# Expert picks moved from the attention stages to the sample stage, with a third buffer for the key pages

**Trace summary.** How to read it: one execution, slowest core, us unless ns; L and a number is a source line. 1 busy time by engine, 2 the same in 40 slices (tenths; PEclk the granted TensorE clock), 3 DMA queues, 4 the chain that set the end, 5 groups by cost and what they waited for, 6 DMA issues and landing times. The chain is left out here.

```text
span 3771.4 us, 32008 instructions
## 1 busy us (share of the span) xinstructions
PE 3160.7 (84%) x10192; PEld 1840.4 (49%) x10192; DVE 2609.9 (69%) x5466; ACT 761.1 (20%) x1798; POOL 1241.9 (33%) x1030
## 2 busy tenths in 40 slices
PE   8798388789782978766998656999999999999995
PEld 4486244355351534422554355555555555555553
DVE  2313776887698646811768995788878888788886
ACT  1101122442212213500222145111111111111112
POOL 0001433334333222200433364444444443434342
PEclk9799689679995987677999778999999999999997
DMA  4234568679944573553996039999999999999996
GB/s 146 88 135 139 222 226 309 263 280 400 369 155 166 182 280 143 200 179 119 377 375 239 28 74 234 379 411 414 413 416 403 411 415 416 414 415 410 411 411 254
DMA packets 328715, 1067.37 MB, mean 283 GB/s; under 512 B 127442, under 2 KB 154722, under 8 KB 242146
## 3 DMA queue, kind: packets, MB, share of 16 engines
q0 software_dynamic: 95728, 687.91, 45.9%
q1 hardware_dynamic: 227426, 368.98, 27.6%
q10 hardware_dynamic: 5392, 8.42, 0.6%
HBM read 1015.95 MB, written 49.27 MB: 282 GB/s over the span
## 5 line engine op out<-in xcount | busy, mean ns | idle before, releaser
L260 POOL DMA_INDIRECT lk_rows<-in_expert_uv,lk_ids x640 | 960.2, 1500 | 1802.8 <-DVE lk_sums L301 1705.0
L270 DVE SCALAR_TENSOR_TENSOR lk_rows<-lk_rows,lk_z_rows 128x1024 f32<-128x1024 f32 x648 | 778.1, 1220 | 271.9 <-DMA lk_rows<-in_expert_uv,lk_ids 214.5
L301 DVE SCALAR_TENSOR_TENSOR lk_sums<-lk_rows,lk_weights,lk_sums 128x1024 f32<-128x1024 f32 x647 | 829.7, 1282 | 37.9 <-DVE lk_sums L301 0.9
L2111 PE MATMUL ps<-ex_a,ex_v 128*128 128x384 f32 x2048 | 678.2, 490 | 45.1 <-DVE accT L2146 29.0
L2098 PE MATMUL ps<-zT_C,ex_u 128*128 128x384 f32 x2048 | 669.6, 488 | 28.8 <-DMA ex_u<-in_expert_uT 26.6
L2111 PEld LDWEIGHTS ps<-ex_a,ex_v 128*128 128x128 f32 x2048 | 389.2, 191 | 329.1 <-DVE accT L2146 45.0
L2098 PEld LDWEIGHTS ps<-zT_C,ex_u 128*128 128x128 f32 x2048 | 389.4, 191 | 303.7 <-DMA ex_u<-in_expert_uT 26.8
L278 ACT ACTIVATE lk_weights<-lk_weights 128x2 f32<-128x2 f32 x324 | 65.9, 203 | 1617.7 <-DVE lk_rows L270 1617.4
L2146 DVE TENSOR_TENSOR accT<-accT,ps 128x384 f32<-128x384 f32 x248 | 126.9, 546 | 86.1 <-PE ps L2111 85.9
L283 ACT ACTIVATE lk_weights<-lk_weights,lk_gates 128x1 f32<-128x1 f32 x640 | 153.5, 286 | 10.5
L2008 PE MATMUL ps<-ga_onehot_i,ga_onehot_j 128*128 128x128 f32 x768 | 99.4, 289 | 22.3 <-ACT ga_stage L2019 7.7
(11 more groups left out here) (579 smaller groups left out, 3891.5 us busy)
## 6 DMA issues: line engine op xcount, KB each, us to landing
ex_u<-in_expert_uT SPq DMA_DIRECT2D x128, 512.0 KB, 15.3
ex_v<-in_expert_v SPq DMA_DIRECT2D x128, 512.0 KB, 12.9
gate_scratch<-ga_stage SPq DMA_DIRECT2D x6, 4096.0 KB, 23.1
ex_gates<-gate_scratch SPq DMA_DIRECT2D x128, 192.0 KB, 9.4
w_merge_A<-in_w_merge SPq DMA_DIRECT2D x8, 1792.0 KB, 7.3
w_merge_B<-in_w_merge SPq DMA_DIRECT2D x8, 1792.0 KB, 10.9
w_merge_C<-in_w_merge SPq DMA_DIRECT2D x8, 1792.0 KB, 11.2
lk_rows<-in_expert_uv,lk_ids POOLq DMA_INDIRECT x640, 11.1
```

What stands on the lines that cost most here:

```text
L260: pool.indirect_dma_start(out=self.slot[:, s, :], out_offset=None, in_=self.a["expert_uv"], in_offset=bass.IndirectOffsetOnAxis(ap=index, ...
L270: self.nc.vector.scalar_tensor_tensor(out=u, in0=u, scalar=1.0, in1=self.z[:, t % 2, :], op0=ALU.mult, op1=ALU.mult, accum_out=self.w[:, t ...
L301: self.nc.vector.scalar_tensor_tensor(out=total, in0=v, scalar=w, in1=total, op0=ALU.mult, op1=ALU.add).then_inc(self.added, 1)
L2111: last = nc.tensor.matmul(ps[:, HB + m % FB, 0:DENSE], V[:, s, m * P:(m + 1) * P], A[:, s, :], start=(c == 0), stop=(c == GC - 1))
```

**Timings so far.**

- median of 3 runs: 3770.83 us
- span of the profiled execution: 3771.4 us
- TensorE busy: 3160.7 us (84%)
- VectorE busy: 2609.9 us (69%)
- ScalarE busy: 761.1 us (20%)
- GpSimd busy: 1241.9 us (33%)
- moved: 1067.37 MB, mean 283 GB/s

**Reference program.**

```python
z = rms_norm(x, g_mix)
rq, rk, rv, aq, ak, av, ga, gb = jnp.split(z @ w_in, IN_SPLITS, axis=-1)
r_out, r_state = retention(rq, rk, rv, log_decay)          # 4 heads, state 128 x 256
a = softmax(q1 k1) - lam * softmax(q2 k2)                  # differential attention, 4 heads
a_out = rms_norm(a @ av, g_subln) * (1.0 - lam_init)
m = sigmoid(ga) * (r_out @ w_br_ret) + sigmoid(gb) * (a_out @ w_br_att)
h = x + m @ w_out
z2 = rms_norm(h, g_ffn)
# channel mixer: 8 heads, each picks 16 of 16,384 one-neuron experts
u = jnp.take(expert_u, ids, axis=0)
act = gelu(einsum('thkd,td->thk', u, z2)) * gate
v = jnp.take(expert_v, ids, axis=0)
y = rms_norm(h + einsum('thk,thkd->td', act, v), g_final)
```

**Modification.** The attention stages of B and C no longer do a batch beside each step (24 batches, 48 picks, in all). The sample stage does 23 batches (46 picks): two ahead of each of the 8 samples' state updates and seven ahead of the sum over the value pages. Its key pages get three buffers instead of two. One batch more is thereby left to the expert stage.

```diff
--- before.py
+++ after.py
@@ -380,9 +380,9 @@
             norm_phase(nc, a, ps, ident, mem, p, lam, ahead, lookup)
             retention_phase(nc, a, ps, ident, mem, p, state, rows_s, ahead, lookup)
             attention_projection(nc, a, ps, ident, mem, p, kT_dram, rows_s, ahead, lookup)
-            attention_phase(nc, a, ps, ident, mem, p, lam, ahead if p is not C else None, lookup)
+            attention_phase(nc, a, ps, ident, mem, p, lam, ahead if p is not C else None)
             if p is C:
-                sample_phase(nc, a, ps, ident, mem, p, rows_s, lam)
+                sample_phase(nc, a, ps, ident, mem, p, rows_s, lam, look)
             merge_phase(nc, a, ps, mem, p, ahead, p is C, lookup)
             residual_phase(nc, a, ps, ident, mem, p, ahead, h_dram, z_dram, lookup)
             following = None if p is C else parts[p.index + 1]
@@ -906,7 +906,7 @@
                 keep(M, M % 2, NS, s_aqk[:, :].rearrange("p (g d) -> p g d", d=ADQ), s_av[:, :])
 
 
-def attention_phase(nc, a, ps, ident, mem, half, lam, ahead, look):
+def attention_phase(nc, a, ps, ident, mem, half, lam, ahead):
 
     KT, VA = half.KT, half.VA
 
@@ -951,11 +951,6 @@
             if ahead:
                 for k in range(2):
                     ahead.load_merge(sp, half, k)
-
-        @block.gpsimd
-        def _(pool):
-            if look:
-                look.on_pool(pool, N)
 
         @block.tensor
         def _(pe):
@@ -1055,8 +1050,6 @@
                     maximum(s + 1, 1)
                 if t > first and h == 2:
                     square_tile(t - first - 1)
-                if look:
-                    look.on_dve(dve)
             square_tile(M - 1)
             dve.wait_ge(squares, 2 * M)
             nc.vector.tensor_scalar(st[:, 1, :, :], st[:, 0, :, :], 1.0 / ADV, SUB_EPS, ALU.mult,
@@ -1111,19 +1104,19 @@
                     exps(s + 1, 1)
                 if t > first and h == 1:
                     keep_out(t - first - 1)
-                if look:
-                    look.on_act(act)
             keep_out(M - 1)
             act.wait_ge(mean, 1)
             nc.scalar.activation(st[:, 2, :, :], st[:, 1, :, :], ACT.Sqrt).then_inc(root, 1)
 
 
-def sample_phase(nc, a, ps, ident, mem, half, rows_s, lam):
+def sample_phase(nc, a, ps, ident, mem, half, rows_s, lam, look):
 
 
 
     J = NS * RH
     R = 2 * J
+    BESIDE_STATES, BESIDE_VALUES = 2, 7
+    KR = 3
     with Scope(nc) as ctx:
         def sb(n, shape, dt=F32):
             return mem.place("sa_" + n, shape, half.sample, dt=dt)
@@ -1143,7 +1136,7 @@
         st = sb("st", [R, 8])
         qb = sb("att_q_padded", [P, J * R])
         kT = sb("att_kT", [P, AH, NS])
-        kpg = sb("key_pages", [P, 2, NPAGE, AH, PAGE])
+        kpg = sb("key_pages", [P, KR, NPAGE, AH, PAGE])
         vpg = sb("value_pages", [P, 2, NPAGE, AH * ADV])
         sc = sb("scores", [R, PAST + 1])
         pr = sb("probs", [R, PAST + 1])
@@ -1157,7 +1150,7 @@
         pt = sb("page_table", [1, NS * NPAGE], I32)
         s_tab, s_pt = sem("tables_loaded"), sem("page_table_loaded")
         s_state, state_used, stored = ([sem(f"state_{n}{u}") for u in range(2)] for n in ("loaded", "used", "stored"))
-        k_in = [sem(f"key_pages{u}") for u in range(2)]
+        k_in = [sem(f"key_pages{u}") for u in range(KR)]
         v_in = [sem(f"value_pages{u}") for u in range(2)]
         zeroed, q_turned, q_kept = sem("padding_zeroed"), sem("q_turned"), sem("q_kept")
         kv_ready, state_new = sem("outer_products"), sem("state_new")
@@ -1195,12 +1188,12 @@
                 return sp.value_load(pt[0:1, b * NPAGE + pg:b * NPAGE + pg + 1], min_val=0, max_val=POOL - 1)
 
             def keys(b):
-                if b >= 2:
-                    sp.wait_ge(s_used, b - 1)
+                if b >= KR:
+                    sp.wait_ge(s_used, b - KR + 1)
                 for pg in range(NPAGE):
-                    sp.dma_start(kpg[:, b % 2, pg, :, :],
+                    sp.dma_start(kpg[:, b % KR, pg, :, :],
                                  a["cache_kT"][ds(page(b, pg), 1)].rearrange("o p h n -> p (o h) n")
-                                 ).then_inc(k_in[b % 2], 16)
+                                 ).then_inc(k_in[b % KR], 16)
 
             def values(b):
                 if b >= 2:
@@ -1222,10 +1215,12 @@
             nc.gpsimd.memset(qz[:, :], 0.0).then_inc(zeroed, 1)
             nc.gpsimd.memset(qb[:, :], 0.0).then_inc(zeroed, 1)
             nc.gpsimd.memset(pz[:, :, :], 0.0).then_inc(zeroed, 1)
+            look.on_pool(pool, BESIDE_STATES * NS + BESIDE_VALUES)
 
         @block.scalar
         def _(act):
             for b in range(NS):
+                look.on_act(act, BESIDE_STATES)
                 act.wait_ge(state_new, b + 1)
                 act.dma_start(a["o_ret_s"][b].rearrange("h k v -> k h v"), state[:, b % 2, :, :]
                               ).then_inc(stored[b % 2], 16)
@@ -1237,6 +1232,7 @@
             act.wait_ge(maxed, 1)
             nc.scalar.activation(pr[:, :], sc[:, :], ACT.Exp, bias=st[:, 5:6], scale=SC,
                                  accum_out=st[:, 6:7]).then_inc(exped, 1)
+            look.on_act(act, BESIDE_VALUES)
             act.wait_ge(a_mean, 1)
             nc.scalar.activation(ost[:, 2, :], ost[:, 1, :], ACT.Sqrt).then_inc(a_root, 1)
             for u in range(2):
@@ -1271,10 +1267,10 @@
                                             km[:, b % 2, h * RDK:(h + 1) * RDK], s_rv[:, h * RDV:(h + 1) * RDV],
                                             start=True, stop=True)
                 last.then_inc(kv_ready, 1)
-                pe.wait_ge(k_in[b % 2], 16 * NPAGE * (b // 2 + 1))
+                pe.wait_ge(k_in[b % KR], 16 * NPAGE * (b // KR + 1))
                 for h in range(AH):
                     j = b * AH + h
-                    last = nc.tensor.matmul(ps[0:R, 5, :], qb[:, j * R:(j + 1) * R], kpg[:, b % 2, :, h, :],
+                    last = nc.tensor.matmul(ps[0:R, 5, :], qb[:, j * R:(j + 1) * R], kpg[:, b % KR, :, h, :],
                                             start=(j == 0), stop=(j == J - 1))
                 last.then_inc(s_used, 1)
                 if b:
@@ -1340,6 +1336,7 @@
                                       ps[rows, 1, 0:J].rearrange(by_head, b=NS))
             nc.vector.tensor_copy(kT[:, :, :], ps[:, 2, 0:J].rearrange("p (h b) -> p h b", b=NS)).then_inc(q_kept, 1)
             for b in range(NS):
+                look.on_dve(dve, BESIDE_STATES)
                 dve.wait_ge(s_state[b % 2], 16 * (b // 2 + 1))
                 dve.wait_ge(kv_ready, b + 1)
                 if b + 2 < NS:
@@ -1381,6 +1378,7 @@
             last.then_inc(p_kept, 1)
             dve.wait_ge(self_turned, 1)
             nc.vector.tensor_copy(pnT[:, :], ps[0:NS, 1, 0:R]).then_inc(p_kept, 1)
+            look.on_dve(dve, BESIDE_VALUES)
             dve.wait_ge(summed, 1)
             nc.vector.scalar_tensor_tensor(
                 out=o2[:, :, :], in0=ps[0:R, 3, :].rearrange("p (h e) -> p h e", h=AH), scalar=st[:, 5:6],
```

**After the run.** Slower: a run takes 0.89% more time than it did.

The changed kernel took 3806.43 us (median of 4 runs, 3790.57 to 3810.17) against 3769.26 us before (median of 4): a ratio of 1.0089, 95% interval 1.0068 to 1.0111. It is 37 us slower by the medians, and 35.6 us slower in the profiled executions (spans of 3807.0 and 3771.4 us).

What follows compares the result with a forecast made beforehand. It took VectorE to bound the kernel where the change takes picks out; 3771 - 58 (attention) + 33 (sample stage) + 5 (expert stage) = 3751 us. It predicted 3750 us, between 3710 and 3790.

Steps and rivals of the forecast that it cites:

- That VectorE bounds both attention stages, and about 58 us come back there (26 in B, 32 in C): Attention stages of B and C: VectorE bounds them; without picks they take 78 and 106 us, about 58 us back.
- That 46 picks fit between the waits of the sample stage as far as VectorE goes: Sample stage: 46 picks, 115 us of VectorE work, fit between its waits; stage 184 us, VectorE busy for 25.
- That pages would land 3 to 4 us later per sample, 33 us for the stage: Sample stage: key pages land 3 to 4 us later per sample behind the gathers, value pages likewise, adding 33 us.
- That the third key buffer does not help: Sample stage: third key buffer does not cut TensorE's waits of 5.6 to 5.7 us; state load stands ahead of keys.
- That one batch more costs the expert stage 5 us: Expert stage, full in TensorE and DMA: two picks more, 2 MB at 412 GB/s, cost 5 us.
- The way named for a slower end: Clock stays 0.5 to 0.64, attention gives only 35 us, sample stage grows 55: 3796 us; chance of slower 0.21.

**Why the prediction was wrong.**

The change was forecast to gain 20 us and it lost 37 us. The main cause of the loss: the gathers of the moved picks share the DMA engines with the state, key and value loads on which the sample stage waits one after the other, and these loads land late. Key pages took 8.2 us from issue to landing instead of 3.3, value pages 10.8 instead of 3.1, states 11.2 instead of 4.0; TensorE's waits for key and value pages grew by 79.4 us, and the stage by 78 us. With the same vector work but gathers of 8 rows instead of 128, the stage took 191 us instead of 261, and the whole kernel 3737.2 us, 0.8% faster than before the change; with no picks beside the stage at all, it took 179 us.

*That VectorE bounds both attention stages, and about 58 us come back there (26 in B, 32 in C): right in kind, too much for B.* The end of C's attention came 50.4 us earlier, 18.8 of it from B and 31.6 from C; in five other runs with the same attention code it came 51.1 to 62.6 us earlier. B went to TensorE's own time (77.0 us busy in 82) at a granted clock of 0.50, the lower level of 1.2 GHz, although TensorE had hardly an idle moment. C's clock, a mean of the two levels, rose from 0.64 to 0.73.

*That 46 picks fit between the waits of the sample stage as far as VectorE goes: right for the most part.* With all of this vector work but hardly any gathered data the stage took 191 us, 12 us more than with no picks. With the vector work cut to 64 columns, but all gathers, it still took 242 us and the kernel 3784.07 us.

*That pages would land 3 to 4 us later per sample, 33 us for the stage: this step failed.* The mechanism was named, but its term in the sum was too small by more than half: the stage grew by 78.4 us. The waits for keys grew by 60.0 us (about 22 us at the third sample, about 7.2 us at each of the five behind it) and the waits for values by 19.4 us. The 33 us were small even by their own words, since 3 to 4 us for the keys and as much for the values of 8 samples make 48 to 64 us. The forecast leaned on a mean: the 71 MB of the stage need 172 us at 412 GB/s, less than its length. But the demand comes in bursts. VectorE frees four slots in a row, four gathers of 1 MB go out, and the next sample's loads are asked for right behind them. For the next 10 us or so the DMA engines are full, and later they idle. The DMA view from 1612 to 1626 us, around the end of a burst, shows packets and MB of the gathers' queue (q0) and of SyncE's (q1):

```profile
q0 software_dynamic: 435, 3.10, 55.7%
q1 hardware_dynamic: 1104, 1.57, 31.2%
```

1.57 MB of state and keys pass together with 3.10 MB of gathers: 4.68 MB, 11.4 us at 412 GB/s, of which the loads alone would need 3.8 us. The difference, 7.6 us, is an estimate of what a sample pays. It comes out near the 7.2 us by which TensorE's wait for key pages grew at each of the last five samples, and from the third sample on the samples came 20 to 24 us apart instead of 14 to 17. Once the chain stopped altogether: from 1578 to 1606 us TensorE worked for 0.38 us, while data moved at 415 GB/s.

```profile
1578.00:1606.00 28.00, 0.38 (x2) 0.29 (x2) 18.25 (x30) 2.05 (x9) 8.63 (x6) 0.52 1.03 415
```

There the third sample's state load was held until 1585 us, because its buffer was still being stored: the store of the first sample's state took 17.0 us to land beside the gathers, where such a store took 4.4 us (median) before. The load itself then took 15.2 us more. SyncE's waits in the stage show both holds, for the state's readers on TensorE and for the store, and none for a key buffer:

```profile
SPq L1185 <- PE ps L1256: 85.2, 5, 18.9
...
SPq L1184 <- DMA o_ret_s<-sa_state: 18.1, 2, 17.6
```

How the loads lose their time beside gathers is seen from 1616 to 1620 us, while gathers and the state load asked for at 1613 us are under way:

```profile
q0 software_dynamic: 185, 1.38, 84.7%
q1 hardware_dynamic: 224, 0.23, 18.3%
```

The two queues pass packets nearly one for one, but a packet of the gathers has 7.5 KB here and one of the state load 1.0 KB, so the gathers move six times the bytes. The Trainium skill, "DMA: Bandwidth & Descriptors", section "Queues, rings and completion order", says that each DMA engine takes turns between queues packet by packet and finishes a whole packet before it switches. The trace agrees (185 packets against 224), if the profile's packets are those that the page means, which no run here shows. No run changed the packet size by itself, as the run with gathers of 8 rows cut the bytes with it, so how much of the delay this rule makes stays open.

*That the third key buffer does not help: right.* With two buffers the changed kernel took 3794.28 us, ratio 1.0070 (1.0046 to 1.0094) against 1.0089 (1.0068 to 1.0111) with three. In the queue the state load stands ahead of the keys and waits for the later event. What does help is the order: with the keys of a sample asked for ahead of its state, the wait for keys fell from 95.7 to 58.4 us, the stage to 229 us, and the kernel to 3768.16 us, the time of before (ratio 0.9992, 0.9976 to 1.0008). In that run too each key load went out only when TensorE was done with the keys of two samples earlier, which two buffers allow as well, so the gain is not the third buffer's.

*That one batch more costs the expert stage 5 us: right.* It took 3.5 us more in the changed kernel, and with all 24 batches sent there 120.6 us more, 5.0 us a batch.

*The way named for a slower end (small loads behind whole gathers in the sample stage, +55 us, and only 35 us from attention at an unchanged clock) was right on the loads, and too low there as well (78 us).* Its other half held in part: B's clock stayed at 0.50, but C's rose, and attention gave back 50 us.

**What to carry to other kernels.**

Price a piece of filler work by what the place is short of: a batch of picks (two gathers of 1 MB with their vector work) cost 2.1 us beside the attention steps (50.4 us over 24; up to 2.6 by the other runs), 3.4 us beside the sample stage (78.4 us over 23) and 5.0 us in the expert stage (120.6 us over 24), so it was taken from the cheapest place. The sample stage moved 138 GB/s and its engines idled, and still it was no room for bulk transfers, because its idle time was the latency of small loads in a chain. Bring such loads forward first, then fill; a further buffer does nothing if something ahead of the load in its queue waits longer. Compare bytes and time over one turn of the chain, not over the stage.

**What the runs showed of the hardware beyond that.**

- B's attention kept a granted clock of 0.50 although TensorE was busy for 77 of 82 us, while C's went to 0.73. A fuller TensorE did not by itself bring the higher level. The clock also differed between executions of the same attention code: in C five of six profiled executions had 0.73, and one had 0.86 and took 99 us instead of 113; in B five had 0.50 and one 0.56.
- Loads of 256 KB that landed in 3.1 to 3.3 us with the engines partly idle took 8 to 11 us (median) beside 1 MB gathers, at a mean of only 282 GB/s over the stage.
- With the keys asked for first, the same bytes passed the stage at 322 GB/s instead of 282, so the DMA engines had had room: the chain, not their peak rate, had held the mean down.
